# Own-query products after level 6, modulation steps out of the z stretch, and two stream buffers opened in the last head pair of an encoder block on eight cores

### Which function is being tuned?

```python
def hybrid_layer(x, c, w_ada, b_ada, norm1_w, w_in, conv_w, dn_a_log, dn_dt_bias, dn_out_norm_w,
                 w_dn_proj, q_norm_w, k_norm_w, sink, w_swa_proj, w_out, norm2_w, w_mlp_in, w_mlp_out):
    mod = jnp.dot(jax.nn.silu(c), w_ada) + b_ada
    shift1, scale1, gate1, shift2, scale2, gate2 = jnp.split(mod[:, None, :], 6, axis=-1)
    h = rms_norm(x, norm1_w) * (1.0 + scale1) + shift1
    proj = jnp.dot(h, w_in)
    qkv_dn, z_dn, beta_dn, a_dn, q_sw, kv_sw, gates = split_last(proj, IN_SIZES)
    y_dn = deltanet_branch(qkv_dn, z_dn, beta_dn, a_dn, conv_w, dn_a_log, dn_dt_bias, dn_out_norm_w)
    y_sw = window_gqa_branch(q_sw, kv_sw, q_norm_w, k_norm_w, sink)
    gate_dn, gate_sw = jnp.split(jax.nn.sigmoid(gates), 2, axis=-1)
    merged = gate_dn * jnp.dot(y_dn, w_dn_proj) + gate_sw * jnp.dot(y_sw, w_swa_proj)
    x = x + gate1 * jnp.dot(merged, w_out)
    h = rms_norm(x, norm2_w) * (1.0 + scale2) + shift2
    u = jnp.square(jax.nn.relu(jnp.dot(h, w_mlp_in)))
    return x + gate2 * jnp.dot(u, w_mlp_out)

# deltanet_branch: depthwise conv (5 taps) + SiLU on q, k, v; L2 norm of q, k; then in both directions, by chunks of 64:
    a_kk = jnp.where(strict, jnp.einsum('bhncd,bhnsd->bhncs', k_beta, k) * decay, 0.0)
    t_inv = lax.linalg.triangular_solve(eye + a_kk, jnp.broadcast_to(eye, a_kk.shape),
                                        left_side=True, lower=True, unit_diagonal=True)
    ...
        v_new = u_i - jnp.einsum('bhcd,bhde->bhce', w_i, state)
        o_i = jnp.einsum('bhcd,bhde->bhce', q_i, state) + jnp.einsum('bhcs,bhse->bhce', a_i, v_new)
        state = state * jnp.exp(gl_i)[..., None, None] + jnp.einsum('bhcd,bhce->bhde', k_i, v_new)
```

### What was edited?

Three things are moved and some counts follow them. VectorE's own-query products (`a_t`, `q_d`) go from between the second and the third first inverse to behind level 6; their gram moves from bank 1 to a free part of bank 7. The three modulation blocks behind the gate block `W_GATE + 1` go into the convolution tiles, of which each of the first 22 now has one or two; the tables of masks are loaded in the parts that are used. Two of the four added stream buffers are opened at gate block 29, the other two at `W_MERGE + 6`; for that `k_in`, `v_in` and `vnew` get another place. Besides, two gate rows of each pair go from its front to behind the second state step, GpSimd's first masks wait for the finished first inverse (`t_made`), the third norm sum goes to the third state step, and one split piece of VectorE goes behind the end states.

```diff
--- before.py
+++ after.py
...
 ROWS_FIRST = 4
-ROWS_AT = (*((f"lvl{lvl}", 2) for lvl in range(1, LEVELS)), ("s0v", 2), ("s1r", 2), ("s2r", 2), ("ends", 2), ("oks", 2), ("own", 2))
-ROWS_FRONT = 8
+ROWS_AT = (*((f"lvl{lvl}", 2) for lvl in range(1, LEVELS)), ("s0v", 2), ("s1r", 2), ("nq", 2), ("s2r", 2), ("ends", 2), ("oks", 2), ("own", 2))
+ROWS_FRONT = 6
 ROWS_PAIR = 2 * KT
...
-HIGHS_AT = {"first": 6, "front": 6, **{f"lvl{lvl}": 6 + lvl for lvl in range(1, LEVELS)}, "s0v": 14, "s1r": 16, "s2r": 17, "ends": 18, "oks": 19, "own": 20}
-LOWS_AT = {"first": 4, "front": 5, **{f"lvl{lvl}": 5 + lvl for lvl in range(1, LEVELS)}, "s0v": 13, "s1r": 14, "s1v": 15, "s2r": 16, "s2v": 17, "ends": 18, "own": 19}
+HIGHS_AT = {"first": 5, "front": 5, **{f"lvl{lvl}": 5 + lvl for lvl in range(1, LEVELS)}, "s0v": 13, "s1r": 15, "s2r": 17, "ends": 18, "oks": 19, "own": 20}
+LOWS_AT = {"first": 3, "front": 4, **{f"lvl{lvl}": 4 + lvl for lvl in range(1, LEVELS)}, "s0v": 12, "s1r": 13, "s1v": 14, "s2r": 15, "s2v": 16, "ends": 17, "own": 19}
...
 ADA_PAIRS = N_ADA - ADA_PAIR * HEADS // 2
-ADA_AFTER = {W_GATE + ROWS_PAIR // 4 * p + n: many for p in range(HEADS // 2) for n, many in ((2, 1), (3, 2), (4, 2))}
+ADA_AFTER = {W_GATE + ROWS_PAIR // 4 * p + n: many for p in range(HEADS // 2) for n, many in ((1, 1), (2, 1), (3, 2), (4, 1))}
...
         many = 0
-        if w in (W_SWQ - 1, W_GATE + 1):
+        if w == W_SWQ - 1:
             many = 3
-        elif W_DN <= w < W_Z:
-            many = 2 if (w - W_DN) % 3 == 0 and W_DN < w < W_DN + 19 else 1
+        elif W_DN <= w < W_DN + 22:
+            many = 2 - (w - W_DN) % 2
         elif w in ADA_AFTER:
...
     dk = r("dk", [P, 2, P], BF16)
-    k_in, v_in = r("k_in", [P, 2, SEQ]), r("v_in", [P, 2, SEQ])
     q_in = r("q_in", [P, 2, P])
...
     resid_o = r("resid_o", [P, 4, P])
-    vnew = r("vnew", [P, 4, P])
     batch_n = (4, 3, 3)
...
     a_lvl = [r(f"a_lvl{b}", [P, batch_n[b], P]) for b in range(3)]
+    in_at = phase + 7 * size_of([P, SLOT])
+    assert r.where[0] <= in_at
+    r.where[0] = in_at
+    k_in, v_in = r("k_in", [P, 2, SEQ]), r("v_in", [P, 2, SEQ])
+    vnew = r("vnew", [P, 4, P])
     ym_at = mid.where[0] + 2 * size_of([P, sum(batch_n), P])
...
-    dm_raw = nc.alloc_sbuf_tensor_at("dm_raw", [P, UNITS, M_KINDS, P], FP32, offset=phase)
-    dk_raw = nc.alloc_sbuf_tensor_at("dk_raw", [P, 2, P], FP32, offset=phase + size_of([P, UNITS * M_KINDS, P]))
+    joins_raw = nc.alloc_sbuf_tensor_at("joins_raw", [P, 2, LEVELS, P], FP32, offset=phase)
+    dk_raw = nc.alloc_sbuf_tensor_at("dk_raw", [P, 2, P], FP32, offset=phase + size_of([P, 2 * LEVELS, P]))
...
     u_tok = [r(f"u_tok{b}", [P, 512]) for b in range(2)]
-    assert after_gated + 2 * size_of([P, SLOT]) <= after_act
+    assert in_at == after_gated + size_of([P, SLOT])
     for b in range(2):
         raw.append(nc.alloc_sbuf_tensor_at(f"raw_acc{b}", [P, SLOT], FP32, offset=acc_at + b * size_of([P, SLOT])))
-    for b in range(2):
-        raw.append(nc.alloc_sbuf_tensor_at(f"raw_late{b}", [P, SLOT], FP32, offset=after_gated + b * size_of([P, SLOT])))
+        raw.append(nc.alloc_sbuf_tensor_at(f"raw_late{b}", [P, SLOT], FP32, offset=(in_at, after_gated)[b]))
     out_tok = nc.alloc_sbuf_tensor_at("out_tok", [P, DH], FP32, offset=after_act)
...
-    WIDE = POS_W[W_MERGE + 6]
+    EARLY, WIDE = POS_W[W_GATE + 3 * ROWS_PAIR // 4 + 5], POS_W[W_MERGE + 6]
+    BUFFER, REUSES, LANDED = [], [], []
+    ring = [0, 1, 2, 3]
+    for n in range(len(PLAN)):
+        if n in (EARLY, WIDE):
+            ring = [4 + 2 * (n == WIDE) + b for b in range(2)] + ring
+        b = ring.pop(0)
+        ring.append(b)
+        used = [m for m in range(n) if BUFFER[m] == b]
+        REUSES.append(used[-1] if used else None)
+        LANDED.append(16 * (len(used) + 1))
+        BUFFER.append(b)
...
-        if pos < WIDE:
-            return pos % 4
-        j = (pos - WIDE) % 8
-        return 4 + j if j < 4 else (WIDE + j) % 4
+        return BUFFER[pos]
...
-        if pos < WIDE:
-            return 16 * (pos // 4 + 1)
-        b = buffer(pos)
-        narrow = 0 if b >= 4 else (WIDE - b + 3) // 4
-        return 16 * (narrow + (pos - WIDE) // 8 + 1)
+        return LANDED[pos]
...
-            if n == WIDE:
+            if n == EARLY:
+                sp.wait_ge(ada_summed, ADA_SECTIONS - 1)
+            elif n == EARLY + 1:
+                sp.wait_ge(n_made, 3 * PAIRS)
+                sp.wait_ge(v_turned, 2 * PAIRS)
+            elif n == WIDE:
                 sp.wait_ge(ada_summed, ADA_SECTIONS)
+            elif n == WIDE + 1:
                 sp.wait_ge(o_lo, PAIRS)
-            if 4 <= n < WIDE or n >= WIDE + 4:
-                before, j = PLAN[n - (4 if n < WIDE else 8)]
+            if REUSES[n] is not None:
+                before, j = PLAN[REUSES[n]]
                 if before == "w":
...
         load_pair(0)
-        pool.dma_start(dm_raw[:, :, :, :], unit_masks.rearrange("p (u m n) -> p u m n", m=M_KINDS, n=P)).then_inc(dm_in, 16)
+        masks = unit_masks.rearrange("p (u m n) -> p u m n", m=M_KINDS, n=P)
+        pool.dma_start(keep[:, :, :], masks[:, :, M_KEEP, :]).then_inc(dm_in, 16)
+        pool.dma_start(joins_raw[:, :, :, :], masks[:, 0:2, M_LVL:, :]).then_inc(dm_in, 16)
         pool.dma_start(dk_raw[:, :, :], own_keep.rearrange("p (m n) -> p m n", n=P)).then_inc(dm_in, 16)
...
                     if lvl == 1:
-                        pool.wait_ge(a_made, 3 * p + b + 1)
+                        pool.wait_ge(t_made, 3 * p + b + 1)
                     if p or lvl > 1:
...
         exp_and_ln()
-        act.wait_ge(dm_cast, 3)
         for j in range(2):
...
         gates_to(0, HIGHS_AT["first"])
+        act.wait_ge(dm_cast, 2)
...
                     copy_x(lvl, 1)
-                if lvl == 4:
+                if lvl == 5:
                     gate_values(2 * p)
...
-        def stream_to_ada(i):
-
-            while PLAN[cursor[0]][0] == "ada" and PLAN[cursor[0]][1] < i:
-                ada(PLAN[cursor[0]][1])
-                cursor[0] += 1
-
         def ada_finish(section):
...
         stream_to(W_GATE + 1)
-        dve.wait_ge(dm_in, 32)
-        dve.tensor_copy(keep[:, :, :], dm_raw[:, :, M_KEEP, :]).then_inc(dm_cast, 1)
-        dve.tensor_tensor(joins[:, :, :], dm_raw[:, 0, M_LVL:, :], dm_raw[:, 1, M_LVL:, :], ALU.add).then_inc(dm_cast, 1)
+        dve.wait_ge(dm_in, 48)
+        dve.tensor_tensor(joins[:, :, :], joins_raw[:, 0, :, :], joins_raw[:, 1, :, :], ALU.add).then_inc(dm_cast, 1)
         dve.tensor_copy(dk[:, :, :], dk_raw[:, :, :]).then_inc(dm_cast, 1)
...
         dve.tensor_tensor(zv, zv, par[:, ONW:ONW + P].unsqueeze(1).to_broadcast([P, HEADS, P]), ALU.mult).then_inc(onwz, 1)
-        stream_to_ada(ADA_PAIRS)
...
-        dve.wait_ge(dm_cast, 3)
+        dve.wait_ge(dm_cast, 2)
         dve.wait_ge(le_in, 32)
...
             first_inverse(p, 1)
-
-            dve.wait_ge(decays, 4 * p + 2)
-            for j in range(2):
-                at = slice(2 * j, 2 * j + 2)
-                dve.tensor_tensor(a_t[:, at, :], a_t[:, at, :], part(bank[1], j).unsqueeze(1).to_broadcast([P, 2, P]), ALU.mult)
-                last = dve.tensor_tensor(q_d[:, at, :], q_d[:, at, :], qn[:, j, :].unsqueeze(1).to_broadcast([P, 2, P]), ALU.mult)
-            last.then_inc(own_made, 1)
             first_inverse(p, 2)
...
                     ada_finish(4)
+
+            dve.wait_ge(decays, 4 * p + 2)
+            for j in range(2):
+                at = slice(2 * j, 2 * j + 2)
+                dve.tensor_tensor(a_t[:, at, :], a_t[:, at, :], part(bank[7], 2 + j).unsqueeze(1).to_broadcast([P, 2, P]), ALU.mult)
+                last = dve.tensor_tensor(q_d[:, at, :], q_d[:, at, :], qn[:, j, :].unsqueeze(1).to_broadcast([P, 2, P]), ALU.mult)
+            last.then_inc(own_made, 1)
...
                     lows_to(p, f"s{s}r")
-                lows_to(p, f"s{s}v")
+                if s < 2:
+                    lows_to(p, f"s{s}v")
...
                 dve.scalar_tensor_tensor(out=end[:, :, :], in0=s_3[:, :, :], scalar=par[:, c3:c3 + 1], in1=end[:, :, :], op0=ALU.mult, op1=ALU.add).then_inc(ends_made, 1)
+            lows_to(p, "s2v")
             lows_to(p, "ends")
...
             dve.tensor_tensor(y_lo[:, 2 * p:2 * p + 2, :], bank[5][:, 0:2 * P].rearrange("p (c n) -> p c n", n=P), y_hi[:, 2 * p:2 * p + 2, :].bitcast(FP32), ALU.subtract).then_inc(o_lo, 1)
-        lows_to(PAIRS, "first")
+        lows_to(PAIRS, "front")
         cursor[0] = POS_W[W_MERGE + 1] + 1
...
             pe.wait_ge(ktok_done, 2 * p + 2)
+            if p:
+                pe.wait_ge(own_made, p)
             for j in range(2):
-                last = pe.matmul(part(bank[1], j), kn[:, j, 0:P], qn[:, j, :], start=True, stop=True)
+                last = pe.matmul(part(bank[7], 2 + j), kn[:, j, 0:P], qn[:, j, :], start=True, stop=True)
             last.then_inc(grams, 1)
...
             decay_sums(0, b)
```

(13 more changed lines are left out.)

### What did one profiled run look like?

How to read it: one execution, slowest core, us unless ns; L and a number is a source line. 1 busy time by engine, 2 the same in 40 slices (tenths; PEclk the granted TensorE clock), 3 DMA queues, 4 the chain that set the end, 5 groups by cost and what they waited for, 6 DMA issues and landing times.

```text
span 1306.3 us, 16429 instructions; the slowest of 8 cores (1279.4 to 1306.3 us)
## 1 busy us (share of the span) xinstructions
PE 1120.6 (86%) x6486; PEld 973.8 (75%) x6486; DVE 984.0 (75%) x1152; ACT 711.7 (54%) x1035; POOL 176.2 (13%) x190
## 2 busy tenths in 40 slices
PE   0521999999999996898898898899998899999998
PEld 0321779999999985787787786777876677777776
DVE  3579567897788667765776757775977888889887
ACT  0300846554344457355455445456756677777775
POOL 0000000232111111520431520520000000000000
PEclk9955899999799987787799989997999899999999
DMA  9999495787678779354255253266999699999995
GB/s 289 334 323 337 141 322 168 244 291 262 211 235 269 258 228 315 119 193 166 97 187 172 97 194 129 100 255 206 336 346 366 222 338 348 331 347 346 329 348 208
DMA packets 48220, 326.80 MB, mean 250 GB/s; under 512 B 5632, under 2 KB 6656, under 8 KB 10640
## 3 DMA queue, kind: packets, MB, share of 16 engines
q1 hardware_dynamic: 43248, 307.11, 68.5%
q0 software_dynamic: 4896, 18.65, 4.6%
HBM read 320.50 MB, written 5.24 MB: 249 GB/s over the span
## 4 chain that ended last, share of the span: by engine, by line
PE 62%; DVE 17%; DMA 11%; ACT 7%; issue 4%; SPq 0%; DVEq 0%; ACTq 0%; POOLq 0%
PE bank L1346 16%; PE bank L1348 15%; PE bank L1347 15%; DMA raw<-in_adastream_dram 6%; DVE w_lo L919 6%; DMA raw<-in_wstream_dram 4%; ACT w_hi L511 4%; PE bank L1627 3%; PE bank L1621 3%; DVE ada_acc L897 3%; PE bank L1377 2%; PE bank L1605 1%; ACT scaled L538 1%; DVE amat L1159 1%; ACT act_hi L540 1%
## 5 line engine op out<-in xcount | busy, mean ns | idle before, releaser
L919 DVE TENSOR_TENSOR w_lo<-raw,w_hi 128x1024 fp32r<-128x1024 f32 x284 | 343.9, 1245 | 88.0 <-ACT w_hi L511 85.0
L511 ACT ACTIVATE w_hi<-raw 128x1024 fp32r<-128x1024 f32 x284 | 290.9, 1056 | 144.6 <-DMA raw<-in_wstream_dram 92.0
L1346 PE MATMUL bank<-w_hi,h_hi 128*128 128x512 f32 x416 | 184.0, 442 | 21.4 <-DVE w_lo L919 17.6
L1346 PE MATMUL bank<-act_hi,w_hi 128*128 128x264 f32 (+1 forms) x640 | 186.5, 291 | 0.0
L1348 PE MATMUL bank<-act_lo,w_hi 128*128 128x264 f32 (+1 forms) x640 | 183.2, 286 | 0.0
L1347 PE MATMUL bank<-act_hi,w_lo 128*128 128x264 f32 (+1 forms) x640 | 182.9, 286 | 0.0
L897 DVE SCALAR_TENSOR_TENSOR ada_acc<-raw,csilu,ada_acc 128x2048 f32<-128x2048 f32 x63 | 148.0, 2349 | 31.5 <-DMA raw<-in_adastream_dram 30.4
L1347 PE MATMUL bank<-w_hi,h_lo 128*128 128x512 f32 x416 | 171.6, 413 | 0.0
L1348 PE MATMUL bank<-w_lo,h_hi 128*128 128x512 f32 x416 | 171.5, 412 | 0.0
L491 POOL TENSOR_TENSOR a_lvl<-amat,joins 128x384 f32<-128x384 f32 (+1 forms) x72 | 106.3, 1491 | 168.2 <-DVE amat L1159 94.2
L1347 PEld LDWEIGHTS bank<-act_hi,w_lo 128*128 128x128 f32 x640 | 124.1, 194 | 0.9
(11 more groups left out here) (296 smaller groups left out, 2067.7 us busy)
## 6 DMA issues: line engine op xcount, KB each, us to landing
raw<-in_wstream_dram SPq DMA_DIRECT2D x128, 1024.0 KB, 9.3
raw<-in_adastream_dram SPq DMA_DIRECT2D x80, 1024.0 KB, 9.0
raw_acc<-in_wstream_dram SPq DMA_DIRECT2D x22, 1024.0 KB, 15.0
raw_late<-in_wstream_dram SPq DMA_DIRECT2D x22, 1024.0 KB, 16.2
raw<-in_mostream_dram SPq DMA_DIRECT2D x14, 1024.0 KB, 12.6
raw_acc<-in_mostream_dram SPq DMA_DIRECT2D x10, 1024.0 KB, 13.8
raw<-in_adalast_dram SPq DMA_DIRECT2D x8, 1024.0 KB, 5.4
raw_late<-in_mostream_dram SPq DMA_DIRECT2D x8, 1024.0 KB, 12.1
```

Source lines behind the costliest of these rows:

```text
L511: act.activation(w_hi[q % 4][:, :], raw[buffer(pos)][:, half * PIECE:(half + 1) * PIECE], ACT.Copy).then_inc(hi_done, 1)
L919: dve.tensor_tensor(w_lo[q % 4][:, :], raw[buffer(POS_W[w])][:, half * PIECE:(half + 1) * PIECE], w_hi[q % 4][:, :].bitcast(FP32), ALU.sub ...
L1346: pe.matmul(out, a_hi, b_hi, start=first, stop=False)
```

### How long did it take before?

| what | value |
|---|---|
| median of 3 runs | 1303.75 us (1302.24 to 1304.69) |
| profiled execution, its own time | 1308.08 us |
| span of the slowest core (core 3) | 1306.3 us |
| spans of the 8 cores | 1279.4 to 1306.3 us |
| busy on core 3: PE, DVE, ACT, POOL | 86%, 75%, 54%, 13% |
| 240 to 475 us, convolution tiles: PE, DVE busy | 234.12, 186.84 us |
| 475 to 518 us, z stretch: PE, DVE busy; DMA share | 34.98, 29.39 us; 0.96 |
| 518 to 899 us, four head pairs: length | 381 us |
| 617 to 712 us, second pair: PE, DVE busy; DMA share | 83.56, 67.12 us; 0.45 |
| 899 to 960 us, merge: PE, DVE busy; DMA share | 60.71, 54.21 us; 1.00 |

### What was expected?

TensorE was taken to bound the last third, so the gain had to come ahead of 900 us: -7 us before the pairs and -7 us in four head pairs, together about -14 us, giving 1290 us, range 1280 to 1300.

### Did it help?

Run time went down by 2.8%.

The changed kernel takes 1268.02 us (median of 4 runs) against 1303.51 us before. The ratio is 0.9721, with an interval of 0.969 to 0.9751: 35.5 us faster where 14 were forecast, and outside the range of 1280 to 1300 us. One of the four runs came in a slower state of one die (1344.72 us), which runs of the kernel before show too; such runs count in the medians and are left out of the ratios and ranges here. On another chip it took 1267.41 us against 1303.92 us (ratio 0.969, 0.9644 to 0.9737).

What follows compares the result with a forecast made beforehand.

Steps and rivals of the forecast that it cites:

- The head pairs gain 1.8 us each.: Four head pairs, VectorE's chain between exponents and level 1: net -1.8 us a pair, -7 us for four.
- Own-query products, forecast 1.3 us a pair: Head pairs: four products of 0.41 us leave VectorE's chain for its wait for the first state, -1.3 us a pair.
- GpSimd's masks, forecast nothing, and named as the risk on the slow side: Later GpSimd masks: no gain counted; on the slow side the front gains would be hidden behind them.
- Gate rows and split piece, forecast 0.5 us a pair: Head pairs: split piece behind the end states -1.1 us a pair; two gate rows behind second state step cost 0.6.
- The z stretch and the first exponents gain 8 us, the convolution stretch pays 1.: Ahead of the pairs: weight wait -5 us, first exponents about -3 us, convolution stretch charged 1 us; sum -7 us.
- Two buffers opened earlier give nothing.: Last third of the kernel: two stream buffers opened earlier give about nothing, 0 to -1 us.
- In the last third TensorE sets the pace, and no wait there names a transfer.: From 900 us to the end: ScalarE's splits wait 52.2 us for TensorE to free pieces, none for a transfer.
- The slow side: 1309 us by moved steps paid in full, later masks and a longer state chain.: Convolution stretch +7 us, state chain +1.5 us a pair (+6), front gains hidden: 1309 us; chance of slower 0.06.

### Why was the prediction wrong: the head pairs gave five times what was forecast?

The main cause of the 35.5 us is the order of work inside the four head pairs, which went from 363.2 to 327.2 us (mean of the cores; 359.5 to 326.8 without two cores of the kernel before that ran at a lower granted clock). With all three of its parts undone and the rest of the change left in, the kernel took 1303.1 us against 1303.9 us before, and its pairs 362.7 us. Undone one at a time, they lengthen the pairs by 10.4 us (GpSimd's masks not held back), 9.1 us (own-query products in front) and 17.1 us (gate rows, norm sum and split pieces scheduled as before), together 36.6 us. In the time itself the last is resolved (1286.6 us against 1267.4 us on the same chip). The two smaller ones ran on a chip without the changed kernel. Against the nearest kernel there, the changed one with its added buffers opened later, their fastest runs were 9 us longer (1266.6 and 1266.5 against 1257.2 us); mainly they rest on the stages.

- **"The head pairs gain 1.8 us each."** This is the step that failed: they gained 8.2 to 9.0 us each.
  - *Own-query products, forecast 1.3 us a pair.* Right in kind: 1.3 us left VectorE's chain. The 2.3 us a pair that they cost when put back alone hold up to another 0.7 us because, with the masks held back, one product falls beside a mask (1.11 instead of 0.41 us); 0.4 us in the levels stay unexplained.
  - *GpSimd's masks, forecast nothing, and named as the risk on the slow side.* Holding them until the first inverse is made gained 2.6 us a pair. While a mask of 1.76 us runs, VectorE's subtraction of two SBUF operands takes 1.63 us and ends 0.55 us after the mask; alone it takes 0.69 us. Instructions with an operand in PSUM keep their 0.86 us beside it. The profile of before had shown this: the line that makes the inverse took 1.65 us where the line ahead of it, of the same size, took 0.69. The forecast took durations from the rows without asking why two like instructions differed. The Trainium skill, in "SBUF — State Buffer", section "SBUF: two separate sides", says that a VectorE instruction with two SBUF inputs and a GpSimd instruction that reads SBUF take turns on a shared port pair, each for a whole instruction. These traces agree (0.69 against 1.63 us, and the mask 1.28 against 1.76 us where it started 0.05 us behind another such subtraction).
  - *Gate rows and split piece, forecast 0.5 us a pair; the third norm sum, forecast nothing.* Together they gained 4.3 us, which was run as one piece. Of this 2.8 us lie in the state steps. There the split piece is worth 1.1 us, as forecast: it is all that the last pair gains, which has no norm sum. In the other pairs TensorE had waited 2.07 us for ScalarE's logarithm at the norm sum, ahead of the next state product. With the norm sum a step later that wait is gone, and the two gate rows, charged with 0.6 us, fill the place: at an unchanged clock these pairs went from 14.4 to 11.9 us, so 1.3 us beyond the split piece. The norm sum and the rows were not run apart. The rest lies ahead of the first level (1.0 us, where one split piece fewer stands) and in the levels (0.9 us, cause not shown).
  - *A part of it is TensorE's clock, which the forecast left out.* With the old schedule and its 2.07 us of idling, the granted clock of the next 3.9 us was 0.56 to 0.68 in 15 of 24 cases (2.4 GHz is 1), and the state steps took another 1.5 us; two gate rows took 2.9 instead of 1.6 us. In the other 9 it stayed at 1.00, and in the kernel before it fell in 9 of 24 cases. In the changed kernel it stayed at 1.00 through the state steps read (second pair of one core), which took 11.9 us in all cores.
- **"The z stretch and the first exponents gain 8 us, the convolution stretch pays 1."** The gains came in sum (3.6 and 3.6 us by stages), the price was mis-sized: 5.6 us ahead of the first convolution and 2.3 us in the tiles, so 0.8 us was lost in all. That the moved blocks shorten the z stretch was wrong: with the old stream order and the smaller mask loads it took 27.7 us against 28.7 on the same chip; the way to the first exponents did shrink by 2.8 us. Nor do the masks and the stream share a queue, as the forecast had it: in the trace GpSimd issues the masks and SyncE the stream. In that comparison the new order lost 2 to 4 us ahead of the pairs. The first added block stands in the stream ahead of a weight block on which the attention projection ends: in that spot VectorE sums two modulation blocks in 4.80 us where it had one of 2.35, and ScalarE waits 6.42 us for the weights (0.45 before). The forecast judged room by the busy share of a 235 us stretch (187 us) and not at the block's own place.
- **"Two buffers opened earlier give nothing."** Right: with all four opened at the merge the last pair took the same 80.8 us, and merge and output projection 136.9 us where two kernels with early buffers on the same chip took 136.6 and 135.6.
- **"In the last third TensorE sets the pace, and no wait there names a transfer."** It leans on one core. On that core the waits for transfers were small (0.9 us, not none), but on two others of the same execution they were 12 to 13 us. The MLP takes 3.7 us longer after the change (263.8 us). It was 260.1 to 260.8 us in four variants on one chip and 261.5 to 263.1 us in four on another, and on the latter 262.0 us with pairs of the old length, so most of it goes with the chip.
- **"The slow side: 1309 us by moved steps paid in full, later masks and a longer state chain."** The first term came near (7 us, where 5.6 and 2.3 us were lost up to the last convolution). The other two had the wrong sign.

### What carries over to other kernels?

When two instructions of one shape differ in duration within a few microseconds, look at what the neighbouring engine did in between: GpSimd work belongs beside VectorE's PSUM reads, not beside its two-operand SBUF work. Where an instruction waits for a late operand and all behind it stand still, it can go later and independent work can fill its place: that was worth 1.3 us a pair here, and another 1.5 us wherever the clock had fallen behind the wait. And a block moved in a shared stream is priced at the place where it lands; stream order and schedule are one setting: either one put back without the other lengthened the pairs by 27 to 32 us here.

### What did the hardware show beyond that?

- The same idle spell of 2.07 us on TensorE, behind a stretch at 1.00, was followed by 3.9 us at a granted clock of 0.56 to 0.68 in 15 of 24 cases of one execution and by 1.00 in the other 9; which of the two a pair and core got decided 1.5 us of its state steps.
- The stream's order against the schedule: with the new places and the old schedule the pairs took 376.6 us (344.3 with the matching places), and with the old places and the new schedule 354.7 us (327.3).
